# Layer 1's query linears as two fp32r matmuls on split weights

## The diff under test

The linears of layer 1 on 178 columns use split weights and split activations too. The high and low parts of an activation lie side by side, 356 columns. For each block of 128 rows TensorE multiplies the high weights with all 356 columns, and the low weights with the first 256 (178 high ones, and 78 low ones whose product is small but not wanted by itself) into the same PSUM bank; VectorE then adds the two halves of the bank. ScalarE makes the high parts of the weights and activations; VectorE makes the low parts of the activations; the low parts of the weights are made by GpSimd, or for every second unit outside attention by VectorE. From the odd mixer's output linear on there are three more raw buffers and one more split buffer. The placing of the buffers in SBUF is new.

```diff
+NARROW = 256
+LATE_RAW, LATE_RING = 3, 1
...
-            whole = src in ("hq", "gq") or (src == "hid" and what["l"] == 1)
...
+            self.lows.append("dve" if self.late_from is not None and not self.narrow and len(self.units) % 2 else "pool")
...
+            def narrow_linear(s):
+
+                group, both = s.groups[0], buf["hid1" if s.src == "hid" else s.src]
+                if s.k0 == 0:
+                    tile_free(group)
+                low_done(pe, s.unit)
+                w_hi, w_lo = ring_unit("hi", s.unit), ring_unit("lo", s.unit)
+                for k in range(s.nk):
+                    kk = s.k0 + k
...
+                    c = slice(P * k, P * k + P)
+                    flat = both[:, kk, :, :].rearrange("p t n -> p (t n)")
+                    pe.matmul(bank(group.bank, P, 2 * QUERIES), w_hi[:, c], flat, start=(kk == 0), stop=False)
+                    mm = pe.matmul(bank(group.bank, P, NARROW), w_lo[:, c], flat[:, 0:NARROW], start=False, stop=(kk == s.total - 1))
+                mm.then_inc(sem["tile_done"], 1)
...
@@ ScalarE, weights(n): now for every unit
-                i = sc.split_no[n]
-                if i is None:
-                    return
...
-                copy(buf["w_hi"][:, i % RING, 0:w], buf["w_raw"][:, n % RAW, 0:w]).then_inc(sem["unit_hi"], 1)
+                copy(ring_unit("hi", n)[:, 0:w], raw_unit(n)[:, 0:w]).then_inc(sem["unit_hi"], 1)
...
@@ VectorE, finish(s): low parts of layer 1 too
+                    if s.into != "final":
+                        hi, lo = acts["hq" if s.l else "h"]["s"]
+                        op = low(lo[:, s.n, :], (buf["xq"] if s.l else buf["x"])[:, s.n, :], gain(s.into, s.n), hi[:, s.n, :])
...
+                elif s.evict == "up":
+                    (hi, lo), w = acts[f"hid{s.l}"]["s"], s.tiles[-1][2]
+                    op = dve.tensor_tensor(lo[:, s.i, :], buf["val"][:, 0:w], hi[:, s.i, :].bitcast(F32), ALU.subtract)
...
+            def low_weights(n):
+
+                if n >= len(units) or sc.lows[n] != "dve":
+                    return
+                dve.wait_ge(sem["unit_hi"], n + 1)
+                w = P * units[n][2]
+                dve.tensor_tensor(ring_unit("lo", n)[:, 0:w], raw_unit(n)[:, 0:w], ring_unit("hi", n)[:, 0:w].bitcast(F32),
+                                  ALU.subtract).then_inc(sem["unit_lo_dve"], 1)
+                wrote("unit_lo_dve")
...
@@ VectorE, linear(s): before the eviction's own operation
+                    if s.tiles == [("s", 0, QUERIES)]:
+
+                        both = buf["both_halves"][:, :]
+                        dve.tensor_copy(both, out).then_inc(sem["dve_chain"], 1)
+                        wrote("dve_chain")
+                        link()
+                        chain(dve.tensor_tensor(both, bank(group.bank, P, 2 * QUERIES)[:, QUERIES:2 * QUERIES], both, ALU.add))
+                        link()
+                        out = both
...
@@ VectorE, the walk over the steps
+                if s.kind == "lin":
+                    low_weights(s.unit + LOOK)
                 if s.kind == "lin" and not s.put_off:
                     linear(s)
```

More of the change, by code:

```diff
@@ L124, in __init__ @@
         self.steps, self.units, self.unit_done, self.last_turn = [], [], [], []
-        self.split_units, self.split_no = [], []
+        self.lows, self.late_from = [], None
         self.tiles = self.splits = self.job = self.turn = self.mix = self.silu = self.norms = self.done = 0
@@ L164, in lin @@
         for i, nk in enumerate(chunks):
-            whole = src in ("hq", "gq") or (src == "hid" and what["l"] == 1)
-            self.split_no.append(None if whole else len(self.split_units))
-            if not whole:
-                self.split_units.append(len(self.units))
+            self.lows.append("dve" if self.late_from is not None and not self.narrow and len(self.units) % 2 else "pool")
             self.units.append((weights, k0, nk))
@@ L212, in values, with place_units @@
         self.mix += 1
+    def place_units(self):
+        raw, ring = list(range(RAW)), list(range(RING))
+        self.raw_place, self.raw_before, self.ring_place, self.ring_before = [], [], [], []
+        last_raw, last_ring = {}, {}
+        for n in range(len(self.units)):
+            if n == self.late_from:
+                raw = list(range(RAW, RAW + LATE_RAW)) + raw
+                ring = list(range(RING, RING + LATE_RING)) + ring
+            for order, place, before, last in ((raw, self.raw_place, self.raw_before, last_raw),
+                                               (ring, self.ring_place, self.ring_before, last_ring)):
+                at = order.pop(0)
+                order.append(at)
+                place.append(at)
+                before.append(last.get(at))
+                last[at] = n
+        self.low_no, counts = [], {"pool": 0, "dve": 0}
+        for by in self.lows:
+            counts[by] += 1
+            self.low_no.append(counts[by])
     def sample_scores(self, kind, l):
@@ L458, in schedule @@
             fills.setdefault(4 * c + 4, []).append(lambda c=c: v1_turned(c + 1))
+    sc.late_mixes = sc.mix + 1
     out = sc.attention(jobs, fills, "dil", 1, max(fills))
@@ L461, in schedule @@
     ready = pool_ready + [(out.splits[0] + 1, sc.mix)] + [(0, 0)] * (PAIRS - 1)
+    sc.late_from = len(sc.units)
     splits = residual("odd_out", 1, "gq", ready, "ca1")
@@ L469, in schedule @@
     sc.rest_done, sc.ffn0_last = rest_done, ffn0_last
+    sc.place_units()
     return sc
@@ L483, in buffers @@
     out = [("w_raw", [P, RAW, UNIT], F32, *always)] + both("w", [P, RING, UNIT], *always)
+    out += [("w_raw_late", [P, LATE_RAW, UNIT], F32, "att1", "final")] + both("w_late", [P, LATE_RING, UNIT], "att1", "final")
     out += [("ident", [P, P], F32, *always), ("ones", [P, P], F32, *always), ("gains", [P, len(GAINS), CH], F32, *always),
@@ L522, in buffers @@
     out += both("hid", [P, HID // 2, SLOTS], "ffn0", "ffn0") + [("gate", [P, 2, SLOTS], F32, "ffn0", "ffn0")]
-    out += [("xq", [P, CH, QUERIES], F32, "mix1", "final")] + [("hq", [P, CH, QUERIES], F32, "mix1", "ffn1")]
-    out += [("gq", [P, CH, QUERIES], F32, "mix1", "caout1")]
+    out += [("xq", [P, CH, QUERIES], F32, "mix1", "final"), ("hq", [P, CH, 2, QUERIES], F32R, "mix1", "ffn1"),
+            ("gq", [P, CH, 2, QUERIES], F32R, "mix1", "caout1")]
     out += [("uc", [P, 2, SLOTS], F32, "mix1", "mix1"), ("u_tok", [P, 4, 512], F32, "mix1", "mix1"),
@@ L535, in buffers @@
             ("mvt1", [P, CH, MEM], F32, "cross1", "cross1")]
[L536 removed]
+    out += [("hid1", [P, HID, 2, QUERIES], F32R, "ffn1", "ffn1"), ("gate1", [P, 2, QUERIES], F32, "ffn1", "ffn1")]
     out += [("answer", [P, CH, QUERIES], F32, "final", "final")]
@@ L542 @@
 PLACING = (
[L543 to L552, removed]
+    "qd_ca", "qd_swa", "hq", "mask_d", "sqx", "qc_self", "p_att0", "products_att1", "g_lo", "hid_lo", "g_hi",
+    "products_cross0", "sel_swa", "mn0", "hid1", "no_mask", "p_keep", "p_att1", "vt_dil", "uc", "mkt1", "w_late_lo",
+    "products_att0", "w_late_hi", "mem1", "pool_w", "kt_swa", "q0", "rs_q", "hid_hi", "pool_mat", "hr_hi", "ssum",
+    "sinks", "inv", "qc0", "u", "drawn", "mk0", "mv1", "m0_hi", "delta", "bias", "xq", "pool_gain", "rs2", "rs",
+    "pool_past", "gq", "ident", "sink_exp", "w_hi", "h_lo", "c_gate", "mv0", "k_self", "w_lo", "vt_swa", "qc1",
+    "k0", "mask_1", "v_nat1", "gains", "h_hi", "ssum_mem", "sq_mem", "ssum_q", "x", "v1", "val", "hr_lo", "peak",
+    "both_halves", "sel_ca", "gate", "ones", "mn1", "rs_mem", "ssum0", "zeros", "v_nat0", "mask_s", "mvt1",
+    "mask_a", "conv_w", "mk1", "q1", "mkt0", "conv_past", "m1_hi", "sel_dil", "p_cross0", "p_sample", "m0_lo",
+    "u_tok", "mem0", "sq", "v_self", "mvt0", "v0", "pt_att0", "xr", "pool_past_mat", "k1", "den", "gate1",
+    "pt_att1", "qd_dil", "sq_q", "w_raw", "kt_dil", "u_keep", "pt_cross0", "w_raw_late", "m1_lo", "answer")
 def places(sc):
@@ L590, in program @@
         gate = ctx.enter_context(nc.semaphore("past_waits"))
-        landed = [ctx.enter_context(nc.semaphore(f"unit_landed{i}")) for i in range(RAW)]
+        landed = [ctx.enter_context(nc.semaphore(f"unit_landed{i}")) for i in range(RAW + LATE_RAW)]
         x_landed = [ctx.enter_context(nc.semaphore(f"x_landed{n}")) for n in range(CH)]
@@ L597, in program, with raw_unit, ring_unit, low_done @@
         acts = {"h": {"s": (buf["h_hi"], buf["h_lo"]), "r": (buf["hr_hi"], buf["hr_lo"])}, "g": {"s": (buf["g_hi"], buf["g_lo"])},
-                "hq": {"s": (buf["hq"], None)}, "gq": {"s": (buf["gq"], None)},
-                "hid0": {"s": (buf["hid_hi"], buf["hid_lo"])}, "hid1": {"s": (buf["hid1"], None)},
+                "hq": {"s": (buf["hq"][:, :, 0, :], buf["hq"][:, :, 1, :])}, "gq": {"s": (buf["gq"][:, :, 0, :], buf["gq"][:, :, 1, :])},
+                "hid0": {"s": (buf["hid_hi"], buf["hid_lo"])}, "hid1": {"s": (buf["hid1"][:, :, 0, :], buf["hid1"][:, :, 1, :])},
```

(117 more changed lines are left out.)

10 lines of the change are left out of this document (3 added, 7 removed).

## What the kernel has to compute

```python
def swiglu(h, w_in, w_out):
    g, u = jnp.split(h @ w_in, 2, axis=-1)
    return (jax.nn.silu(g) * u) @ w_out

for l in range(DEPTH):                                   # two layers
    x = x + mixer[l](rms_norm(x, norm_mix[l]))           # w_in, attention and conv or pooling, w_out
    x = x + cross_attn(rms_norm(x, norm_ca[l]), mk, mv, w_ca_q[l], w_ca_o[l])
    x = x + swiglu(rms_norm(x, norm_ffn[l]), w_ffn_in[l], w_ffn_out[l])
y = rms_norm(x, norm_final)
```

## The kernel as it stood

| | before |
|---|---|
| time, median of 3 runs | 1515.06 us (1511.84 to 1587.89) |
| profiled execution, slowest core (core 5) | span 1535.4 us |
| spans of the 8 cores in it | 1500.9 to 1535.4 us |
| PE busy | 1455.6 us (95%) |
| DVE / ACT / POOL busy | 518.5 / 448.9 / 376.2 us |
| chain that ended last, share of PE | 84% |
| granted TensorE clock, mean by core | 0.931 to 0.966 |

### Its profile

One profiled execution on the slowest core, in us unless ns is written; L12 is line 12 of the kernel. 1 busy time (PEld: TensorE's weight loads), 2 busy tenths in 40 slices (PEclk: granted clock), 3 DMA queues, 4 the chain that ended last, 5 costly groups with the idle time before them and its releaser, 6 DMA issues.

```text
span 1535.4 us, 24332 instructions; the slowest of 8 cores (1500.9 to 1535.4 us)
## 1 busy us (share of the span) xinstructions
PE 1455.6 (95%) x9874; PEld 1373.2 (89%) x9874; DVE 518.5 (34%) x1371; ACT 448.9 (29%) x975; POOL 376.2 (25%) x173
## 2 busy tenths in 40 slices
PE   3899899999999999999999999999979999999997
PEld 3899787699999799999999999999968787899997
DVE  6444455625224444122211222222533423221211
ACT  6111444525323344422221222233312321221100
POOL 2122110024731127633333333334311000000000
PEclk9899986678999999999999999999989988778998
DMA  6111200022651114522222222222332134245664
GB/s 191 64 55 50 74 29 28 1 83 72 193 175 42 51 61 148 196 83 82 65 73 85 96 83 80 69 70 92 118 97 107 45 115 160 82 162 186 208 206 150
DMA packets 45873, 154.62 MB, mean 101 GB/s; under 512 B 5975, under 2 KB 9455, under 8 KB 44355
## 3 DMA queue, kind: packets, MB, share of 16 engines
q1 hardware_dynamic: 40280, 134.64, 26.6%
q10 hardware_dynamic: 5483, 18.43, 3.6%
HBM read 145.03 MB, written 8.05 MB: 100 GB/s over the span
## 4 chain that ended last, share of the span: by engine, by line
PE 84%; DVE 6%; ACT 3%; DMA 3%; issue 2%; POOL 0%; DVEq 0%; ACTq 0%; SPq 0%
PE psum L837 73%; PE psum L948 2%; PE psum L905 2%; DMA w_raw<-in_w 2%; PE psum L916 1%; PE psum L894 1%; PE psum L938 1%; DVE p_att L1439 1%; ACT p_att L1142 1%; PE psum L877 1%; DVE ssum L1229 1%; DVE h_lo L1232 1%; DMA vt_swa<-in_vt_swa 1%; DMA vt_dil<-in_vt_dil 1%; PE psum L981 1%
## 5 line engine op out<-in xcount | busy, mean ns | idle before, releaser
L786 POOL TENSOR_TENSOR w_lo<-w_raw,w_hi 128x1024 fp32r<-128x1024 f32 (+1 forms) x162 | 375.1, 2319 | 821.2 <-ACT w_hi L1016 821.0
L837 PE MATMUL psum<-h_hi,w_hi 128*128 128x298 f32 (+2 forms) x1296 | 396.7, 306 | 4.5 <-DVE k L1368 3.6
L837 PE MATMUL psum<-h_lo,w_hi 128*128 128x298 f32 (+2 forms) x1296 | 392.1, 303 | 0.0
L837 PE MATMUL psum<-h_hi,w_lo 128*128 128x298 f32 (+2 forms) x1296 | 391.9, 302 | 0.0
L837 PEld LDWEIGHTS psum<-h_hi,w_hi 128*128 128x128 f32 x1296 | 249.0, 192 | 7.0 <-DVE k L1368 4.3
L837 PEld LDWEIGHTS psum<-h_hi,w_lo 128*128 128x128 f32 x1296 | 249.1, 192 | 0.0
L837 PEld LDWEIGHTS psum<-h_lo,w_hi 128*128 128x128 f32 x1296 | 248.8, 192 | 0.2
L1016 ACT ACTIVATE w_hi<-w_raw 128x1024 fp32r<-128x1024 f32 (+1 forms) x162 | 161.4, 999 | 204.3 <-PE psum L837 138.8
L837 PE MATMUL psum<-hq,w_raw 128*128 128x178 f32 x896 | 156.4, 341 | 2.3 <-DVE k L1368 1.4
L837 PEld LDWEIGHTS psum<-hq,w_raw 128*128 128x128 f32 x896 | 152.9, 210 | 5.1 <-issue 2.0
L837 PE MATMUL psum<-hid_hi,w_lo 128*128 128x298 f32 x352 | 105.8, 300 | 0.0
(11 more groups left out here) (225 smaller groups left out, 2121.2 us busy)
## 6 DMA issues: line engine op xcount, KB each, us to landing
w_raw<-in_w SPq DMA_DIRECT2D x234, 512.0 KB, 3.8
w_raw<-in_w SPq DMA_DIRECT2D x16, 192.0 KB, 2.3
w_raw<-in_w SPq DMA_DIRECT2D x8, 384.0 KB, 3.9
x<-in_x SPq DMA_DIRECT2D x8, 298.0 KB, 9.0
xr<-in_x SPq DMA_DIRECT2D x8, 284.0 KB, 9.8
mem<-in_mem ACTq DMA_DIRECT2D x2, 1024.0 KB, 5.9
out_mk<-mk ACTq DMA_DIRECT2D x2, 1024.0 KB, 6.8
out_mv<-mv ACTq DMA_DIRECT2D x2, 1024.0 KB, 5.6
```

Of the source, the lines that this page charges most:

```text
L786: pool.tensor_tensor(buf["w_lo"][:, i % RING, 0:w], buf["w_raw"][:, n % RAW, 0:w], buf["w_hi"][:, i % RING, 0:w].bitcast(F32), ALU.subtrac ...
L837: mm = pe.matmul(out, buf[w][:, slot, c], x[:, kk, a:b], start=(kk == 0 and i == 0), stop=(kk == s.total - 1 and i == len(terms) - 1))
```

## Expected

The prediction took TensorE to bound the stretch before, and ordered VectorE and ScalarE work to outweigh its gain in the feed-forward after; +18 +6 -7 +13 = +30 us gave 1545 us, range 1492 to 1580.

## Measured

New time over old: 1.0668, so slower.

| | before | after |
|---|---|---|
| undisturbed executions | 1511.84 to 1515.13 us | 1614.06 and 1614.59 us |
| span of the core compared below | 1504.8 us (core 2) | 1612.8 us (core 6) |
| PE busy, same cores | 1417.4 us (94%) | 1447.7 us (90%) |
| DVE / ACT / POOL busy | 518.8 / 448.8 / 376.4 us | 718.2 / 538.5 / 503.7 us |
| chain that ended last: PE / DVE / ACT | 82% / 7% / 3% | 69% / 17% / 6% |

The change makes the kernel 6.7% slower: ratio 1.0668, 95% interval 1.0645 to 1.0691. Two executions after and most cores of the profiled one before ran at a lowered clock (medians with them 1654.83 and 1515.1 us), so undisturbed executions are compared, in the experiments too, and core 2 stands for before.

What follows compares the result with a forecast made beforehand.

Steps and rivals of the forecast that it cites:

- the other engines eat TensorE's gain: Layer 1 linears: added VectorE and ScalarE work, in order with waits, consumes the 30 us taken off TensorE.
- a loop of ScalarE's copies: Feed-forward gate and up pair: ScalarE and VectorE steps sum to 6.0 us, where TensorE needed 5.1 and would need 4.5.
- each VectorE operation was priced at 0.34 us: Evictions of the changed linears: each gets a copy and an add on VectorE, 0.34 us each.
- +18: Feed-forward gate and up linears: the 22 pairs get longer by about 18 us.
- the output linears: Mixer and cross-attention outputs: the 16 residual linears go the way of the feed-forward pairs, 6 us longer.
- what TensorE saves: Layer 1 linears: a block goes from 0.32 to 0.28 us, taking 30 us off TensorE over 752 blocks.
- the down linears give back 7 us: Down linears, three units to an eviction: they stay bound by TensorE and give back 7 us.
- attention and hand-overs: Attention stages and hand-overs between stages, where each eviction lies on the path: about 13 us more.

Runs made afterwards that it cites:

- both edits: Changed kernel with the sum of the halves written back to PSUM and VectorE's low weights made behind the eviction: 1535.25 us median, ratio 1.0121.

## Afterwards

### Why the prediction was right about the direction and wrong about the size

The forecast was 1545 us, slower by 2%; it became 1614, slower by 6.7% and above the range, which ended at 1580. The leaning to slower was right (a chance of 0.43 against 0.40 for within 2%).

**The main cause.** The gate and up linears of layer 1, where more than half of the lost time lies, no longer run at TensorE's pace, but at that of a closed loop of VectorE and ScalarE: 8.0 us for a pair of a gate and an up linear, against 4.84 before. Of the 8.0, 1.95 us is one VectorE multiply that stands still (2.30 us in place of 0.34) while GpSimd subtracts low weights. Writing the sum of the halves to PSUM, so that the operation behind it reads one operand there, took this stall away: 6.25 us a pair, and the kernel took 1563.7 us, 3.5% slower than before in place of 6.7% and inside the range. So about half of the slowdown is the stall; the rest stays without it. With VectorE's low weights made behind each eviction as well, not ahead of it, it was 5.25 us and 1.2%; with seven eighths of the low weights left out on top, 4.50 us and 0.6% faster than before.

**Right: that the other engines eat TensorE's gain, and how.** The prediction added up a loop of ScalarE's copies, VectorE's low weights, three gate operations, the wait for Silu and four more operations, and got 6.0 us. The chain after is such a loop of VectorE and ScalarE, and without the stall it comes to 8.0 - 1.95 = 6.05 us. That the sums agree so closely is in part luck: the chain holds eight VectorE operations besides the low weights where the prediction counts seven, and it waits for ScalarE's weight copy behind Silu, not for the whole of Silu.

**Wrong: each VectorE operation was priced at 0.34 us wherever its operands lie.** This is the step that failed. The prediction took 0.34 us from a multiply whose operands did not meet GpSimd, and did not ask what GpSimd does at that moment. The change moved the sum of the halves into SBUF, so the multiply behind it reads two operands from SBUF, and it made the low weights on GpSimd in the same stretch. With the stall the loop is 8.0, and the gate and up linears cost +63 us, not +18; with the sum of the halves in PSUM they cost +28 (133.4 us against 105.2). The trace of the kernel before had the sign, in layer 0 (core 5):

```profile
169.64 2.38 POOL L786 TENSOR_TENSOR w_lo<-w_raw,w_hi 128x1024 fp32r<-128x1024 f32 x1 [18.80 <-ACT w_hi L1016]
...
170.28 2.37 DVE L1255 TENSOR_TENSOR g_lo<-val,g_hi 128x596 fp32r<-128x596 f32 x1 [1.03 <-ACT g_hi L1016]
```

This VectorE subtraction has both operands in SBUF. It took 0.78 us where it met no GpSimd subtraction; here it took 2.37 and ended 0.63 us behind GpSimd's. The Trainium skill ("SBUF — State Buffer", section "Who interferes with whom") says that a VectorE instruction with two SBUF inputs contends with a GpSimd instruction that reads SBUF, and that one with at most one SBUF input, outside the modes that use both ports, does not. The trace agrees: 2.30 us with two operands in SBUF beside GpSimd, 0.34 with one in PSUM, 0.35 with two in SBUF and GpSimd idle.

**Wrong size: the output linears.** Forecast +6 us for the 16 residual linears of the mixer and cross-attention outputs; the two stages got 13.4 and 15.4 us longer, hand-overs included. In every second linear of the mixer's output the residual add stood still for the same reason: 1.99 us at 1249.04, with GpSimd at work from 1248.48 to 1250.82. But with the sum of the halves in PSUM, where no residual add took more than 0.35 us, the stages were still 9.3 and 11.1 us longer than before, so the stall is worth about 4 us in each. TensorE's clock has a part in the rest, which the prediction did not price: over these stages it was granted 0.80 and 0.82 of full speed, against 0.96 and 1.00 before, and with the sum of the halves in PSUM 0.92 and 0.84. In the changed kernel, behind a wait of 2.61 us for low weights TensorE stepped at 0.51 us a block in place of 0.28 from 1251.62 to 1256.73 us, at the lower of its two levels (1.2 GHz). No run separates how the 9.3 and 11.1 us divide between the loop and the clock.

**Wrong size: what TensorE saves.** The fp32 block was taken as 2 x 0.16 = 0.32 us, from 18 records in 2.88 us. That span holds the tail of the last record (0.31 us): (2.88 - 0.31)/17 is 0.151, so a block took 0.302. The 0.28 after was right. So 752 blocks save 0.022 each, 17 us and not 30. That error took part of the slowdown out of the forecast: a pair took 4.84 us before, not 5.1. (The 18 us for 22 pairs were also short of the prediction's own 22 x 0.9 = 20.)

**Wrong: the down linears give back 7 us.** They gave back nothing to speak of (-0.3 with the end of the kernel): their 176 blocks took 55.6 us in the changed kernel, against 56.5 before. TensorE still waited for low weights there, 3.0 us in all, and behind the longest wait, 1.89 us, it stepped at 0.51 us a block from 1554.1 to 1557.2 us (granted clock 0.51 from 1554.0 to 1557.5), which cost another 1.5 us or so. With both edits and the subtraction cut short, the blocks took 49.3 us, 0.28 each.

**Near in size, cause not shown: attention and hand-overs.** Forecast +13 us; the two attention stages alone got 4.6 and 10.8 us longer, and the hand-overs between the other stages were not measured apart. The stall, which the forecast left out, is in these stages too: the four evictions of the odd mixer's q took 1.46 to 2.44 us.

### What to carry to other kernels

When a change gives work to engines that were idle, lay their operations out as a loop, in program order with each wait, before comparing busy times: VectorE was busy 45% of the span here and yet set the pace of the feed-forward. Ask of every VectorE operation with two operands in SBUF whether GpSimd runs beside it; leaving one operand in PSUM was enough to free the multiply. And a wait that names the last engine to arrive (TensorE for GpSimd's low weights) can be a symptom: preparing the weights one unit earlier shortened the kernel by less than half a per cent.

### What the runs showed of the hardware

- The stall between VectorE and GpSimd lasts to the end of the operation that is under way: a 178-column multiply with both operands in SBUF took 2.30, 1.66 or 0.83 us depending on how much of GpSimd's 2.3 to 2.5 us was left when it came, each time ending 0.20 us behind GpSimd, and 0.34 beside it with an operand in PSUM.
- It goes the other way too. Where a VectorE subtraction with both operands in SBUF had started just ahead (1433.97 us for 0.34, GpSimd from 1434.07, with VectorE's low weights behind the eviction), GpSimd's operation took 2.50 us in place of 2.34.
- Removing one stall moved it to the next such operation that met GpSimd: to VectorE's low weights with the sum of the halves in PSUM (1.43 in place of 1.23 us), and to the second multiply with the low weights moved as well (0.83 in place of 0.34).
